# One change to the chunk stage of a two-layer decoder: nine matrix products a chunk are left out

## The chip, the cores and the metric

One core of a Trainium2 chip runs the whole program. The metric is the time of one execution in device microseconds (us); the median of several executions is compared.

## The reference, cut to what matters

Two layers of a decoder run over a prompt of 16 + 1024 positions and over 8 samples of 4 positions. Layer 0 mixes tokens by latent attention, layer 1 by RWKV-7 time mixing; each is followed by a squared-ReLU MLP. The change lies in the time mixing, which in the reference is a scan over positions:

```
def _wkv_step(S, inp):
    r, w, k, v, a, b = inp
    sa = jnp.einsum('bhvk,bhk->bhv', S, a)
    S = S * w[:, :, None, :] + sa[..., None] * b[:, :, None, :] + v[..., None] * k[:, :, None, :]
    return S, jnp.einsum('bhvk,bhk->bhv', S, r)
...
    S_T, y = lax.scan(_wkv_step, wkv0.astype(jnp.float32),
                      (tm(r), tm(decay), tm(k), tm(v), tm(-kk), tm(kk * a)))
```

There are 16 heads of 64 keys by 64 values.

## The kernel before

The program runs its stages one after the other: latent attention, MLP, the projections of the time mixing, the chunk stage, a tail of 48 positions, output projection, MLP, final norm. In the chunk stage the scan is taken in eight chunks of 128 positions. What the steps inside a chunk add to one another is a triangular system for each head; its inverse is built from 16x16 blocks up to 32, 64 and 128.

TensorE's order is written out by hand in `chunk` (line 1052). Chunk 0 and chunk 7 stand alone and chunks 1 to 6 are a loop of three rounds of two chunks (line 1135). A chunk has two halves (d = 0 and 1) of eight heads each, with these steps:
- `b_with_r` and `k_with_both` (975, 978): products of keys, masked by VectorE (line 2580).
- `level_16` (991), `level_32` (1010) and `level_64` (1028): each level is a chain of small products, where each product needs the one before it as copied out of PSUM by ScalarE or VectorE. `level_32` ends in a product by XT, after ScalarE's `take_w_32` (2061, copies of line 2064). `level_64` turns blocks (`turn`, line 451) after `take_x_32` (copies of line 2070), multiplies after `take_turned` (line 1710), multiplies once more after `take_w_64` (line 2078), and `take_x_64` (line 2082) copies the last result.
- Between a product and the one that needs it stand fillers, useful work of other parts (`turn_b_k`, `bonus_sums`, `key_sums`, `first_sums`, `before_keys`, `gates`).
- `finals` (1068): the solution, the new state for VectorE (line 2735), the outputs. In the second half of chunks 1 to 7 `turn_z` of the chunk before stands in it (eight transposes).

PSUM's eight banks are two rings of four: `ra`, drained by ScalarE, and `rv`, drained by VectorE. `bank()` of a ring waits until the next bank is drained. `narrow` (982) is a wait by itself for the result that the next product needs (`apart`, line 445), and takes the next bank.

`keep_busy` (919) is one product of the identity with 256 columns of a table in float32, which the trace shows as two instructions. It goes into the next bank of a ring without counting it as filled, so that the work behind it writes over it; nothing reads it. It stands at nine places of a chunk: in `level_16` of the second half, in `level_32`, twice in `level_64` and at the head of `finals` in both halves. At seven of these `narrow` follows at once, and in `finals` a wait for the copy of line 2082.

```
            def keep_busy(ring):

                b = ring.bank()
                mm(b[:, 0:2 * P], ident, table[:, 0:2 * P], True, True)
...
            def narrow(ring, drained):

                apart(ring.drained, ring.filled.value(min(ring.filled.n - drained, 3)))
                return ring.bank(free=True)
```

Of the kernel before, what the change touches and what calls it, by code (L numbers as in the profile page):

```python
# [18 lines left out]
P = 128  # L19
# [140 lines left out]
def program(nc, A, O):  # L160
    ctx = ExitStack()
    with ctx:
# [12 lines left out]
        table = sb("table", [P, NTABLE])  # L175
# [51 lines left out]
        ident, ones, halves, rot = tab("ident"), tab("ones"), tab("halves"), tab("rot")  # L227
# [207 lines left out]
        def _(pe):  # L435
            here = Tally(meet_s)
            ra = Fill(pe, BA, a_filled, a_drained)
            rv = Fill(pe, BV, v_filled, v_drained)
# [3 lines left out]
            def mm(out, lhsT, rhs, first, last, group=False):  # L442
                return pe.matmul(out, lhsT, rhs, start=first, stop=last, skip_group_check=group)  # L443
# [58 lines left out]
            b = rv.bank()  # L502
# [35 lines left out]
            for t in range(NQ + 1):  # L538
                w = QT if t < NQ else ND
                b = ra.bank()  # L540
# [6 lines left out]
            with pe.Fori(0, H // 2) as i:  # L547
# [13 lines left out]
                for hh in range(2):  # L561
# [3 lines left out]
                    for t0, n in [(0, 4), (4, 4), (8, 2)]:  # L565
                        b = ra.bank()
# [5 lines left out]
                    b = ra.bank()  # L572
# [6 lines left out]
                    b = ra.bank()  # L579
# [231 lines left out]
            for half in range(2):  # L811
                b = ra.bank()
# [103 lines left out]
                b = ra.bank(free=ra.filled.n - summed_at <= 3)  # L916
                ra.done(turn(b[0:w, 0:P], bonus_rows[:, 0:w], P))

            def keep_busy(ring):

                b = ring.bank()
                mm(b[:, 0:2 * P], ident, table[:, 0:2 * P], True, True)

            def gates(c, w):
                gc_b.wait(pe, c)
                for at, n in GATES:
# [64 lines left out]
            def level_16(c, d, ma, filler):  # L991

                apart(x4_b.sem, c * x4_b.per + d + 1)
                b = narrow(rv, rv.filled.n - 3)
                for j in range(8):
                    for rows, cols in diagonal(8 * d + j):
                        ins = mm(b[rows, j * 64:(j + 1) * 64], ma[rows, cols], X4[rows, j * 64:(j + 1) * 64], True, True)
                rv.done(ins)
                w4_at = rv.filled.n
                filler()  # L1000
                if d == 1:
                    keep_busy(rv)
                b = narrow(rv, w4_at)
                for j in range(8):
                    h = 8 * d + j
                    for rows, _ in diagonal(h):
                        ins = mm(b[rows, j * 32:(j + 1) * 32], W4[rows, j * 64:(j + 1) * 64], XD[rows, h * 32:(h + 1) * 32], True, True)
                rv.done(ins)

            def level_32(c, d, ma, filler):  # L1010

                apart(x5_b.sem, c * x5_b.per + d + 1)
                b = narrow(ra, ra.filled.n - 3)
                for j in range(8):
                    for rows, cols in diagonal(8 * d + j):
                        ins = mm(b[rows, j * 64:(j + 1) * 64], ma[rows, cols], X5[rows, j * 64:(j + 1) * 64], True, True)
                ra.done(ins)
                w5_at = ra.filled.n
                filler()
                xt_b.wait(pe, c, d + 1)  # L1020
                keep_busy(ra)
                b = narrow(ra, w5_at)
                for j in range(8):
                    for rows, cols in diagonal(j):
                        ins = mm(b[rows, j * 64:(j + 1) * 64], W5[rows, j * 64:(j + 1) * 64], XT[rows, cols], True, True)
                ra.done(ins)

            def level_64(d, ma, fillers):

                crossed_at = ra.filled.n  # L1030
                fillers[2]()
                keep_busy(ra)
                b = narrow(ra, crossed_at)
                for j in range(8):
                    ins = turn(b[0:64, j * 64:(j + 1) * 64], XT[0:64, j * P:j * P + 64], 64)
                ra.done(ins)
                turned_at = ra.filled.n
                fillers[0]()
                keep_busy(ra)
                b = narrow(ra, turned_at)  # L1040
                for j in range(8):
                    h = 8 * d + j
                    ins = mm(b[64:P, j * 64:(j + 1) * 64], ma[0:64, h * P + 64:(h + 1) * P], XW6[0:64, j * 64:(j + 1) * 64], True, True)
                ra.done(ins)
                w6_at = ra.filled.n
                fillers[1]()
                b = narrow(ra, w6_at)
                for j in range(8):
                    ins = mm(b[0:64, j * 64:(j + 1) * 64], XW6[64:P, j * 64:(j + 1) * 64], XT[64:P, j * P + 64:(j + 1) * P], True, True)
                ra.done(ins)  # L1050

            def chunk(c, par, nth, finish=True, prepare=True, wn=P):

                ar, v, ma = AR[par], vt[par], MA[par]

                def first_sums(d):

                    s_b.wait(pe, c)
                    b = ra.bank()
                    for k in range(4):  # L1060
                        mm(b[:, k * P:(k + 1) * P], ar[:, 4 * d + k, 0, :], Sm[:, 4 * d + k, :], k == 0, False, True)
                    for j in range(8):
                        h = 8 * d + j
                        ins = mm(b[:, j * RN:(j + 1) * RN], NR[:, j * 2 * P:j * 2 * P + P],
                                 v[:, h * RN:(h + 1) * RN], False, j == 7, True)
                    ra.done(ins)

                def finals(d, taken, stated):

                    keep_busy(ra)  # L1070
                    ra.wait_drained()
                    b = ra.bank()
                    for j in range(8):
                        ins = mm(b[:, j * RN:(j + 1) * RN], XT[:, j * P:(j + 1) * P],
                                 P1[:, j * RN:(j + 1) * RN], True, True)
                    ra.done(ins)
                    sa_at = ra.filled.n
                    taken()
                    ra.wait_drained(ra.filled.n - sa_at)

                    b = rv.bank()
                    for k in range(4):
                        ct = 4 * d + k
                        mm(b[:, k * P:(k + 1) * P], Btok[:, ct * P:(ct + 1) * P], SA[:, k * P:(k + 1) * P], True, False)
                        ins = mm(b[:, k * P:(k + 1) * P], Ktok[:, ct * P:(ct + 1) * P], v[:, ct * P:(ct + 1) * P], False, True)
                    rv.done(ins)
                    stated()

                    b = ra.bank()
                    for k in range(4):  # L1090
                        mm(b[:, k * P:(k + 1) * P], ar[:, 4 * d + k, 1, :], Sm[:, 4 * d + k, :], k == 0, False, True)
                    for j in range(8):
                        h = 8 * d + j
                        mm(b[:, j * RN:(j + 1) * RN], RR[:, j * P:(j + 1) * P], SA[:, j * RN:(j + 1) * RN], False, False, True)
                        ins = mm(b[:, j * RN:(j + 1) * RN], NR[:, j * 2 * P + P:j * 2 * P + 2 * P], v[:, h * RN:(h + 1) * RN],
                                 False, j == 7, True)
                    ra.done(ins)

                def nothing():
                    pass  # L1100

                def when(flag, f):
                    return f if flag else nothing

                r_b.wait(pe, c)
                b_with_r(0, ar)
                bk_b.wait(pe, c)
                k_with_both(0, 0, ar)
                k_with_both(0, 1, ar)
                level_16(c, 0, ma, lambda: turn_b_k(c, P))  # L1110
                level_32(c, 0, ma, lambda: bonus_sums(c, P))
                bonus_at = ra.filled.n - 1
                v_in[par].wait(pe, nth)
                level_64(0, ma, [when(prepare, lambda: key_sums(c + 1, wn)), lambda: first_sums(0), lambda: turn_bonus(P, bonus_at)])
                finals(0, when(prepare, lambda: rates(c + 1, wn, 0)), when(prepare, lambda: (rates(c + 1, wn, 1), key_scales(c + 1, wn))))

                b_with_r(1, ar)
                k_with_both(1, 0, ar)
                k_with_both(1, 1, ar)
                level_16(c, 1, ma, nothing)  # L1120
                if wn == TAIL:
                    before_keys_tail(AR[1 - par])
                elif prepare:
                    before_keys(c + 1, AR[1 - par])
                level_32(c, 1, ma, when(finish, lambda: gates(c - 1, P)))
                level_64(1, ma, [nothing, lambda: first_sums(1), nothing])
                finals(1, when(finish, lambda: turn_z(c - 1, P, Y[1 - par])), nothing)

# [1813 lines left out]
```

How the kernel before makes its waits and increments, by code:

```python
    def bank(self, free=False, ahead=0):  # L109
        n = self.filled.n + ahead
        if n >= len(self.banks) and not free:
            self.eng.wait_ge(self.drained, self.filled.value(len(self.banks) - 1 - ahead))
        return self.banks[n % len(self.banks)]
# [4 lines left out]
    def wait_drained(self, back=0):  # L119
        self.eng.wait_ge(self.drained, self.filled.value(back))
# [8 lines left out]
    def wait(self, eng, chunk, n=None):  # L130
        eng.wait_ge(self.sem, chunk * self.per + (self.per if n is None else n))
# [8 lines left out]
    def bank(self):  # L140
        self.eng.wait_ge(self.filled, self.drained.value(-1))
        return self.banks[self.drained.n % len(self.banks)]
# [12 lines left out]
    def settle(self):  # L156
        self.eng.wait_ge(self.last.sem, self.last.value())
# [268 lines left out]
        def meet(eng, here):  # L426
            here.add(eng.drain())
            here.n += 4
            eng.wait_ge(meet_s, here.n)
# [14 lines left out]
            def apart(semaphore, value):  # L445
                pe.wait_ge(semaphore, value)
                pe.sem_inc(narrow_s, 1)
# [4 lines left out]
            def norm(scratch, n):  # L453
                for at, w in PIECES:
                    sq_t.expect()
                    pe.wait_ge(sq_s, sq_t.n)
                    b = ra.bank()
                    for k in range(n):
                        ins = mm(b[:, 0:w], ones, scratch[:, k, at:at + w], k == 0, k == n - 1)
                    ra.done(ins)
# [1 line left out]
            def normed():  # L463
                norm_t.expect(3)
                pe.wait_ge(norm_s, norm_t.n)
# [1500 lines left out]
            def signal(ins, beat):  # L1967
                ins.then_inc(beat.sem, 1)
```

## Time and profile before

| | us |
|---|---|
| median of 3 runs | 3763.13 |
| lowest and highest | 3762.69, 3771.59 |
| the profiled execution's own time | 3772.5 |
| its span, first to last instruction | 3770.6 |
| PE busy (matmuls) | 3504.3 |
| PEld busy (weight loads) | 3087.3 |
| DVE, ACT, POOL busy | 1742.5, 979.5, 581.2 |

PE is TensorE's matmuls and PEld its weight loads, DVE is VectorE, ACT ScalarE, POOL GpSimd. PEclk is the share of TensorE's full clock that the throttle granted: 1.00 is 2.4 GHz and 0.50 is 1.2 GHz, the two levels that it has; a value between them is a mean over a stretch that had both. Ends of matmuls are modelled, so the starts are what to go by; a row's time in brackets is the idle time before it and what ended it.

### The profile page before, as it was taken

How to read it: one execution, taken by the hardware profiler on the slowest of the kernel's cores; microseconds unless marked ns; L12 is line 12 of the kernel's file. 1: busy time of each engine (PE TensorE's matmuls, PEld its weight loads, DVE VectorE, ACT ScalarE, POOL GpSimd, SP SyncE). 2: the span in 40 equal slices, each digit the busy share in tenths (PEclk: the TensorE clock that was granted, in tenths of full speed). 3: DMA queues.
4: the chain of work that ended last, by engine and by line, in shares of the span. 5: the costliest groups of instructions: out<-in, count | busy, mean ns of one | idle time of the engine just before them, and what ended most of it. 6: DMA issues, size and time to landing. Idle time of an engine off the chain costs nothing.

```text
span 3770.6 us, 63196 instructions
## 1 busy us (share of the span) xinstructions
PE 3504.3 (93%) x24684; PEld 3087.3 (82%) x24684; DVE 1742.5 (46%) x3227; ACT 979.5 (26%) x1800; POOL 581.2 (15%) x232
## 2 busy tenths in 40 slices
PE   9999998998999999999998588888899899999996
PEld 6667676656999999987898477777786799999996
DVE  3545453214444444454220567677521644444444
ACT  2223233502111111112221455565510211111111
POOL 0000000000111111111231122232130122222210
PEclk9999998989999999999999689999969999999998
DMA  2222112401111111021122101001150111111101
GB/s 99 56 75 59 52 52 93 164 35 46 56 44 44 44 44 44 22 75 52 50 89 84 56 13 46 24 24 33 38 184 0 56 45 44 44 44 44 44 22 46
DMA packets 151318, 206.49 MB, mean 55 GB/s; under 512 B 42542, under 2 KB 126433, under 8 KB 150786
## 3 DMA queue, kind: packets, MB, share of 16 engines
q1 hardware_dynamic: 145122, 184.55, 15.1%
q0 software_dynamic: 6048, 19.73, 1.6%
q8 instruction: 122, 2.00, 0.2%
q14 instruction: 26, 0.21, 0.0%
HBM read 173.87 MB, written 50.82 MB: 60 GB/s over the span
## 4 chain that ended last, share of the span: by engine, by line
PE 63%; issue 6%; DVE 6%; PEld 5%; ACT 2%; DMA 1%; SPq 0%; POOL 0%; ACTq 0%; PEldq 0%; DVEq 0%; POOLq 0%
PE bank L443 60%; PEld bank L443 5%; PE bank L451 2%; DVE arena L2239 1%; DVE arena L2514 1%; DVE hT L2580 1%; DVE std L2236 1%; SPq L1289 0%; DVE arena L2531 0%; ACT arena L2045 0%; DVE x_mix L2478 0%; DVE n L2239 0%; DMA arena<-arena 0%; DVE arena L2562 0%; ACT arena L1710 0%
## 5 line engine op out<-in xcount | busy, mean ns | idle before, releaser
L443 PE MATMUL bank<-arena 128*32 128x128 f32 (+18 forms) x8088 | 1156.2, 340 | 115.5 <-DVE hT L2580 26.8
L443 PEld LDWEIGHTS bank<-arena 128*128 128x128 f32 (+7 forms) x8088 | 830.6, 181 | 422.5 <-issue 133.6
L2251 DVE TENSOR_TENSOR hT<-hT,bank 128x384 f32<-128x384 f32 (+1 forms) x816 | 426.8, 526 | 524.4 <-PE bank L443 524.4
L443 PE MATMUL bank<-n_hi,up_hi 128*128 128x384 f32 (+1 forms) x1536 | 502.2, 327 | 27.2 <-DVE n_lo L2408 14.2
L443 PE MATMUL bank<-u_hi,dn_hi 128*128 128x384 f32 (+1 forms) x1536 | 501.1, 326 | 0.0
L443 PE MATMUL bank<-u_lo,dn_hi 128*128 128x384 f32 (+1 forms) x1536 | 499.9, 325 | 0.0
L443 PE MATMUL bank<-n_hi,up_lo 128*128 128x384 f32 (+1 forms) x1536 | 499.5, 325 | 0.0
L443 PE MATMUL bank<-n_lo,up_hi 128*128 128x384 f32 (+1 forms) x1536 | 499.4, 325 | 0.0
L443 PE MATMUL bank<-u_hi,dn_lo 128*128 128x384 f32 (+1 forms) x1536 | 496.1, 323 | 0.0
L1710 ACT COPY arena<-bank 128x512 f32<-128x512 f32 (+12 forms) x573 | 265.0, 497 | 881.5 <-PE bank L443 611.6
L1552 POOL TENSOR_TENSOR up_lo<-arena,up_hi 128x2048 fp32r<-128x2048 f32 x32 | 151.2, 4725 | 1604.2 <-ACT up_hi L1866 1604.2
L2432 DVE TENSOR_TENSOR arena<-arena 128x384 f32<-128x384 f32 (+1 forms) x192 | 160.8, 837 | 436.7 <-ACT arena L1882 436.7
L443 PEld LDWEIGHTS bank<-n_hi,up_hi 128*128 128x128 f32 x1536 | 289.7, 189 | 28.1 <-issue 28.1
L443 PEld LDWEIGHTS bank<-n_lo,up_hi 128*128 128x128 f32 x1536 | 290.1, 189 | 0.0
L443 PEld LDWEIGHTS bank<-n_hi,up_lo 128*128 128x128 f32 x1536 | 289.7, 189 | 0.0
L443 PEld LDWEIGHTS bank<-u_hi,dn_lo 128*128 128x128 f32 x1536 | 289.4, 188 | 0.0
L443 PEld LDWEIGHTS bank<-u_lo,dn_hi 128*128 128x128 f32 x1536 | 288.3, 188 | 0.0
L443 PEld LDWEIGHTS bank<-u_hi,dn_hi 128*128 128x128 f32 x1536 | 288.0, 187 | 0.0
L1882 ACT ACTIVATE arena<-bank 128x384 f32<-128x384 f32 (+1 forms) x192 | 89.9, 469 | 597.1 <-PE bank L443 597.1
L1552 POOL TENSOR_TENSOR dn_lo<-arena,dn_hi 128x2048 fp32r<-128x2048 f32 x32 | 147.6, 4613 | 583.2 <-ACT dn_hi L1872 583.2
L443 PE MATMUL bank<-arena,hT 64*64 64x64 f32 (+4 forms) x2486 | 191.4, 262 | 48.2 <-ACT arena L2045 25.8
L443 PEld LDWEIGHTS bank<-arena,hT 64*64 64x64 f32 (+2 forms) x2486 | 167.3, 170 | 75.4 <-issue 72.5
(201 smaller groups left out, 3888.7 us busy)
## 6 DMA issues: line engine op xcount, KB each, us to landing
arena<-in_ffn_w_up SPq DMA_DIRECT2D x32, 1024.0 KB, 6.3
arena<-in_ffn_w_down SPq DMA_DIRECT2D x32, 1024.0 KB, 8.2
arena<-past_scratch SPq DMA_DIRECT2D x32, 640.0 KB, 8.1
past_scratch<-in_cache_kv_latent SPq DMA_DIRECT2D x128, 128.0 KB, 2.4
hidden_scratch<-hT SPq DMA_DIRECT2D x1, 4288.0 KB, 13.8
past_scratch<-in_cache_k_rope SPq DMA_DIRECT2D x128, 32.0 KB, 2.1
arena<-in_rwkv_w_r SPq DMA_DIRECT2D x4, 1024.0 KB, 6.5
r_scratch<-arena POOLq DMA_DIRECT2D x8, 512.0 KB, 5.8
```

The lines of the kernel that those rows point to most:

```text
L443: return pe.matmul(out, lhsT, rhs, start=first, stop=last, skip_group_check=group)
L451: return pe.transpose(out, src, ident[0:rows, 0:rows])
L1552: lo_t.add(pool.tensor_tensor(lo[:, :, :], raw[:, :, :], hi[:, :, :].bitcast(F32), ALU.subtract))
L1710: lane.do(act.copy(dst, b if view is None else view(b)), ring.drained)
L1882: lane.do(act.activation(relu[(u_t.n - 1) % 4][:, 0:w], b[:, 0:w], ACT.Relu), ring.drained)
L2236: lane.do(dve.reciprocal(std[:, at:at + w], std[:, at:at + w]))
L2239: ins = dve.scalar_tensor_tensor(out=dst[:, k, at:at + w], in0=src[:, k, at:at + w], scalar=prm[:, k, row:row + 1], in1=std[:, at:at + w], ...
L2251: lane.do(dve.tensor_tensor(hT[:, k, at:at + w], hT[:, k, at:at + w], b[:, 0:w], ALU.add), ring.drained)
L2432: lane.do(dve.tensor_tensor(r, r, r, ALU.mult))
L2514: lane.do(dve.tensor_tensor(out, a, b, op))
L2580: lane.do(dve.tensor_tensor(dst.rearrange("p (h z w) -> p h z w", h=heads, z=2)[:, :, z, :], b[:, 0:heads * n].rearrange("p (h w) -> p h w ...
```

## The change

`keep_busy` and its five calls in the code (nine in a chunk, as four of them stand in code that both halves run) are left out. Nothing else is changed.

```
-            def keep_busy(ring):
-
-                b = ring.bank()
-                mm(b[:, 0:2 * P], ident, table[:, 0:2 * P], True, True)
-
...
                 filler()
-                if d == 1:
-                    keep_busy(rv)
                 b = narrow(rv, w4_at)
...
                 xt_b.wait(pe, c, d + 1)
-                keep_busy(ra)
                 b = narrow(ra, w5_at)
...
                 fillers[2]()
-                keep_busy(ra)
                 b = narrow(ra, crossed_at)
...
                 fillers[0]()
-                keep_busy(ra)
                 b = narrow(ra, turned_at)
...
                 def finals(d, taken, stated):
 
-                    keep_busy(ra)
                     ra.wait_drained()
```

## Rows read from the trace of the kernel before

**Rows 1.** Chain of waits in the chunk stage (2128 to 2711 us), by line.
```profile
by line: PE bank L443 63.9%; issue 9.1%; PE bank L451 4.6%; DVE arena L2514 3.7%; DVE hT L2580 3.5%; ACT arena L2045 2.5%; DVE arena L2531 2.3%; DVE arena L2562 1.6%; DVE arena L2546 1.3%; DVE hT L2611 0.9%; ACT arena L2070 0.9%; ACT arena 
```

**Rows 2.** Windows: a steady chunk, and seven chunks (us, engines busy, PEclk, DMA).
```profile
2292.08:2367.12 75.04, 65.02 (x758) 56.06 (x754) 52.06 (x86) 42.84 (x93) 20.73 (x10) 0.91 0.10 30
...
2139.22:2661.42 522.20, 453.48 (x5262) 392.84 (x5258) 360.83 (x596) 297.50 (x646) 136.20 (x66) 0.91 0.08 26
```

**Rows 3.** Instructions on the tile `table`: the products (ns least, median, longest; first, last).
```profile
L443 PE MATMUL bank<-table x144: 379/382/796, 2139.2 to 2710.5; 128*128 128x256 f32 x144
```

**Rows 4.** Timeline of PE in a steady chunk: start, us, instructions, idle time before.
```profile
2319.44 0.70 PE L443 MATMUL bank<-table 128*128 128x256 f32 x2
2322.64 1.82 PE L443 MATMUL bank<-arena,hT 64*64 64x32 f32 x32 [2.50 <-DVE hT L2611]
...
2332.13 0.59 PE L443 MATMUL bank<-table 128*128 128x256 f32 x2
2332.66 1.15 PE L443 MATMUL bank<-arena 64*64 64x64 f32 x32
2333.74 0.70 PE L443 MATMUL bank<-table 128*128 128x256 f32 x2
2334.74 0.60 PE L451 MATMUL bank<-table,arena 64*64 64x64 f32 x8 [0.30 <-ACT arena L2070]
2335.28 0.70 PE L443 MATMUL bank<-table 128*128 128x256 f32 x2
2336.11 1.11 PE L443 MATMUL bank<-arena,hT 64*64 64x64 f32 x16
...
2341.04 0.70 PE L443 MATMUL bank<-table 128*128 128x256 f32 x2
2341.78 2.00 PE L443 MATMUL bank<-arena 128*128 128x64 f32 x16
2343.61 1.04 PE L451 MATMUL bank<-table,arena 128*128 128x128 f32 x8
...
2352.57 4.59 PE L443 MATMUL bank<-arena 64*128 64x128 f32 x32 [1.58 <-issue]
...
2367.12 0.71 PE L443 MATMUL bank<-table 128*128 128x256 f32 x2
2367.76 1.15 PE L443 MATMUL bank<-arena 64*64 64x64 f32 x32
```

**Rows 5.** Timeline of PE, the first half of another chunk.
```profile
2439.63 1.22 PE L443 MATMUL bank<-table 128*128 128x256 f32 x2
2440.78 1.81 PE L443 MATMUL bank<-arena 64*64 64x64 f32 x32
...
2443.52 0.60 PE L451 MATMUL bank<-table,arena 64*64 64x64 f32 x8 [0.24 <-ACT arena L2070]
...
2445.64 0.53 PE L443 MATMUL bank<-arena,hT 64*64 64x64 f32 x6 [0.31 <-ACT arena L1710]
```

**Rows 6.** Timeline of ACT, the copy ahead of `level_32`'s last product in rows 4.
```profile
2330.43 0.74 ACT L2064 COPY arena<-bank 32x256 f32<-32x256 f32 x2 [1.19 <-PE bank L443]
```

**Rows 7.** Timeline of PE in `level_64` of chunk 0's second half.
```profile
2180.85 0.60 PE L451 MATMUL bank<-table,arena 64*64 64x64 f32 x8 [1.58 <-ACT arena L2070]
```

**Rows 8.** Windows: chunk 0's second half, and the same steps later (columns as rows 2).
```profile
2181.38:2190.76 9.38, 9.25 (x61) 8.52 (x59) 8.93 (x30) 1.75 (x3) 4.24 (x3) 0.58 0.30 112
2335.28:2341.04 5.76, 5.63 (x60) 5.05 (x58) 5.41 (x26) 1.75 (x3) 2.01 (x2) 1.00 0.67 205
2190.76:2204.31 13.55, 12.88 (x77) 12.38 (x76) 5.93 (x8) 1.17 (x2) 0.00 (x0) 0.66 0.01 1
2341.04:2352.57 11.53, 9.91 (x84) 9.27 (x83) 8.82 (x14) 3.49 (x7) 3.66 (x3) 1.00 0.24 81
...
2182.86:2199.93 17.07, 16.39 (x84) 15.61 (x83) 11.49 (x34) 2.33 (x4) 2.84 (x2) 0.50 0.17 62
...
2322.80:2329.60 6.80, 6.05 (x76) 5.69 (x75) 4.89 (x7) 3.21 (x8) 0.00 (x0) 0.50 0.01 4
```

More of the change, by code:

```diff
@@ L917, in turn_bonus @@
                 ra.done(turn(b[0:w, 0:P], bonus_rows[:, 0:w], P))
-            def keep_busy(ring):
-                b = ring.bank()
-                mm(b[:, 0:2 * P], ident, table[:, 0:2 * P], True, True)
             def gates(c, w):
@@ L1000, in level_16 @@
                 filler()
-                if d == 1:
-                    keep_busy(rv)
                 b = narrow(rv, w4_at)
@@ L1020, in level_32 @@
                 xt_b.wait(pe, c, d + 1)
-                keep_busy(ra)
                 b = narrow(ra, w5_at)
@@ L1031, in level_64 @@
                 fillers[2]()
-                keep_busy(ra)
                 b = narrow(ra, crossed_at)
@@ L1038, in level_64 @@
                 fillers[0]()
-                keep_busy(ra)
                 b = narrow(ra, turned_at)
@@ L1068, in finals @@
                 def finals(d, taken, stated):
-                    keep_busy(ra)
                     ra.wait_drained()
```

## The prediction

> **What bounds the kernel now.** I read the chain of waits first, over the chunk stage alone, since the change touches nothing else: TensorE's products hold two thirds of it, and the rest is spread over many short steps of VectorE and ScalarE [rows 1]. So the stage is one long chain that goes back and forth between the engines, and TensorE carries most of it. Then the windows of whole chunks: a chunk takes 75.0 us and seven take 522.2, of which PE is busy 453.5, at a granted clock of 0.91 [rows 2]. That clock is the second thing to see. With its two levels, 0.91 means that 2 x 0.09, some 18% of the stage, passes at 1.2 GHz.
>
> Then the products themselves: 144 instructions of 382 ns in the median, 72 pairs, from 2139 to 2711 us [rows 3]. Last, the timeline of PE around each of the nine places, where the question is whether the instruction behind the product was already allowed to start, or waited anyway.
>
> **The products that cover a wait: nothing to gain.** In `level_16` of the second half the product takes 0.70 us and PE then sits idle for 2.50 more until VectorE's line 2611 [rows 4]. Without it the wait is 3.2 us and ends when it did. In `level_64` idle time follows the first product (0.30 and 0.24 us), and after the second in the first half too (0.31 us) [rows 4, 5], each ended by ScalarE's copy. The second product of `level_64` in the second half and the one in `finals` show no idle time behind them, but the next instruction starts 0.83 and 0.74 us after the product did, against 0.53 to 0.64 where nothing is waited for [rows 4]; that too is a wait, for the copies of lines 1710 and 2082. At these places the cover that goes is the product's own, and the wait behind it sets the same start. Seven places a chunk, 56 products, cost nothing now by themselves.
>
> **The products on the path: a gain.** The two in `level_32` are different. The copy that they would cover (line 2064) ends at 2330.43 + 0.74 = 2331.17, and the product starts only at 2332.13 because the filler before it was longer [rows 4, 6]. The next product follows at 2332.66, after 0.53 us; in the first half it is 0.64 (2367.12 to 2367.76) [rows 4], and 1.15 where the clock is at 1.2 GHz (2439.63 to 2440.78) [rows 5]. Reading all sixteen in the same way: in the first half five of eight stand at the low clock, so 5 x 1.15 + 3 x 0.64 = 7.7 us; in the second half the one of chunk 0 covers a wait, which leaves 7 x 0.53 = 3.7 us (the last chunk's taken like the others). Together 11.4 us. What is late next is the copy of line 2070, which waits for the product behind and moves up with it, so I count the whole. The bounds: below, 8 us, if the low-clock ones come to be at the full clock (16 x 0.5); above, 72 x 0.7 = 50 us if every product were on the path, which rows 4 exclude for 56 of them. I take 11.4.
>
> The removed weight loads lie beside their products. The removed wait of `bank()` was for a bank that `narrow`, or the wait in `finals`, waits for anyway; no other engine waits for any of them, and no DMA moves.
>
> **What the products also do: the clock.** Rows show that the clock falls behind stretches where PE is little at work, and at which price. After the wait of 2.50 us (ended at 2322.64) it is at 0.50 from 2322.8 to 2329.6 [rows 4, 8]. This happens already and will go on. The telling place is `level_64` in the second half of chunk 0, where ScalarE was late by once and PE idled for 1.58 us behind a product [rows 7]. From 2182.9 to 2199.9, 17.1 us, the clock stood at 0.50 although PE was busy for 16.4 of them [rows 8]: what follows there are products of 64 columns behind weight loads of 128, and they did not bring it back.
>
> The price, by the same steps in a later chunk at clock 1.00: from `level_64`'s second product to that of `finals` 9.38 against 5.76 us, +3.6; from there to the next chunk's first product 13.55 against 11.53, and the later one includes a 1.58 us gap and eight transposes of 1.0 us that chunk 0 has not [rows 4, 8], so 13.55 - 8.95 = +4.6. A loss of the clock here costs from 3.6 us (back by `finals`) to 8.2 (as in chunk 0). I take 5, nearer the lower end, as from chunk 1 on the transposes stand behind `finals`, and in chunk 0 the clock came back with products of 128 columns.
>
> Now the change. Without its products `level_64` has two bare waits close together. In the second half 0.7 + 0.3 and about 0.8 us, 1.7 in the 2.4 us from 2333.7 to 2336.1 [rows 4]; in the first half 0.7 and 0.9 us in some 3 us [rows 5]. That is as much idle time as the 1.58 us that lost the clock in chunk 0. `finals` gets a bare wait of 0.7 us more, in the middle of products of 64 columns. So I expect the clock to fall there in some half-chunks, and to stay down until after `finals`. How many of the 15 (chunk 0's second half lost it already) can't be read from one execution, since the same idle time does or doesn't lose it, depending on what stands around it. Bounds: 0 and 15. I take 6: half of the seven second halves, where the waits lie closest, and a third of the eight first halves.
>
> **The sum.** 6 x 5 = 30 us lost, 11.4 won: +18.6, so 18. The profiled execution takes 3772.5 us by itself (span 3770.6), 9.4 above the median of the runs; the step is added to the median: 3763.1 + 18 = 3781 us.
>
> **The rivals.**
> 1. *The clock does not care; only the path counts.* Then the 11.4 us are won: 3752 us. For it: 56 products are short, and in every later chunk the 0.3 us gaps did no harm. Against it: chunk 0 [rows 7, 8]. It decides if no, or one, half-chunk more loses the clock. Two or three losses (10 to 15 us) leave no change, 3763 us.
> 2. *Every half-chunk loses it.* 15 x 5 - 11 = +64, 3827 us; at chunk 0's whole price 15 x 8.2 - 11 = +112. This is the forecast's mechanism at its full size, and it decides from the point where the bare waits alone suffice wherever they stand. For it speaks chunk 0's second half, where one bare wait of this size sufficed although three products stood around it; against it, the waits are split in two here.
>
> The Trainium skill's page "TensorE: Matmul & The Clock Gate", in the section "A second HAM failure mode: psum-queue depth-cycling", tells of a kernel whose engine idles so often for moments between groups of matmuls, as it cycles through PSUM banks, that its clock swings between the two levels. By that rule the second rival holds, and the sum would be its +64; the rows show one such loss in eight chunks, in which products cover these moments, and that is no contradiction.
>
> 3. *VectorE takes over.* In the second half it works on the next chunk's inverses, off the chain. If TensorE got faster there, VectorE could end last. It is busy 52 of 75 us [rows 2], so there is slack, and it could only cap the gain; it adds nothing to a loss.
>
> **How the numbers follow.** A measurement of this kernel can tell about 0.3%, 11.3 us, from no change. Forecast (four to nine losses, +9 to +34 us): 0.46, of which 0.10 lies within 0.3%. Two or three losses: 0.13, no change. First rival: 0.21; its 11.4 us lie on the border, so I give 0.12 to faster and 0.09 to the same. Second rival: 0.20, slower. So faster 0.12, same 0.32, slower 0.56. The range goes from the first rival's 3751 to 3827, where the second begins; about 0.1 lies above and little below. The forecast's own range is 3772 to 3797.
>
> **What would show it.** In the profile after: no products on `table`; `level_32`'s last product right behind the filler; the waits of rows 4 and 5 longer by the product, their ends unmoved; PEclk over the chunks below 0.91, with stretches at 0.50 that begin behind `level_64` and last through `finals`. If those stretches are absent and the time is not lower by 11 us, the reading of `level_32` is wrong; if the time falls by clearly more, so is that of the seven covered places.

## The result, and the profile after

The kernel became slower, by far more than was forecast: 3849.28 us in the median of 4 runs (3828.97 to 3858.29), against 3762.91 for the kernel before. The ratio is 1.0214, with a 95% interval from 1.0174 to 1.0254, so about 80 us (65 to 96; the two medians lie 86 apart); forecast were 18, and the range ended at 3827. The profiled execution took 3847.07 us, 74.6 more than that of before.

The line numbers used below are lower by 11 in the kernel after: line 2724 there is line 2735 before, 2059 is 2070, 2053 is 2064, 1997 is 2008, 1699 is 1710, 2071 is 2082. In the runs further down they are shifted by a few lines in the same way.

The windows view from the first to the last time that VectorE takes a new state (line 2735, sixteen times, so a stretch of fifteen half-chunks) shows the whole difference. Kernel before, then kernel after; the columns are those of rows 2.

```profile
2155.68:2715.65 559.97, 486.38 (x5643) 420.64 (x5644) 389.27 (x668) 317.32 (x699) 148.62 (x75) 0.91 0.09 27
```
```profile
2155.50:2790.67 635.17, 535.33 (x5507) 488.62 (x5508) 378.68 (x668) 317.57 (x695) 148.46 (x75) 0.76 0.08 24
...
2431.60:2435.02 3.42, 1.29 (x32) 1.06 (x27) 3.25 (x6) 2.21 (x5) 2.89 (x2) 1.00 0.21 46
2435.02:2452.08 17.06, 16.39 (x91) 15.97 (x92) 11.34 (x34) 3.51 (x6) 2.10 (x2) 0.50 0.24 84
2472.60:2476.00 3.40, 2.07 (x39) 1.77 (x40) 1.51 (x2) 2.15 (x5) 0.00 (x0) 1.00 0.00 0
2476.00:2493.00 17.00, 16.33 (x91) 15.57 (x90) 2.29 (x3) 7.58 (x16) 7.04 (x3) 0.50 0.01 2
```

The stage takes 75.2 us more, about as much as the execution. PE is busy for 49.0 us more (535.33 against 486.38) although 136 of its instructions are gone, so most of the loss is not the bare waits themselves: the work that is left runs slower. The granted clock falls from 0.91 to 0.76. With two levels a mean of 0.76 says that 2 x 0.24 of 635 us, some 305 us, passed at 1.2 GHz, against 101 before: 204 us more at the low clock, and 75.2 / 204 = 0.37 us lost for each, net of what the change wins on the path. The four lower rows are two halves in a row. In each the clock is at 1.00 through `level_64`'s first waits and then at 0.50 for 17 us, in which PE is busy for 16.3 to 16.4. Rows 8 showed one such stretch in the second half of chunk 0; now 14 of the 16 halves have one of 17 us or more: all eight second halves and six of the eight first.

The timeline of PE of the kernel after, in the first of these halves, answers rows 4 from `level_32`'s last product on.

```profile
2431.05 1.15 PE L443 MATMUL bank<-arena 64*64 64x64 f32 x32
2433.57 0.60 PE L451 MATMUL bank<-table,arena 64*64 64x64 f32 x8 [1.36 <-ACT arena L2059]
2434.93 1.86 PE L443 MATMUL bank<-arena,hT 64*64 64x64 f32 x16 [0.76 <-ACT arena L1699]
2436.72 2.07 PE L443 MATMUL bank<-arena 128*128 128x128 f32 x8
2438.59 3.51 PE L443 MATMUL bank<-std,hT 128*128 128x64 f32 x16
2442.03 1.97 PE L443 MATMUL bank<-arena 64*64 64x64 f32 x16
2444.67 3.67 PE L443 MATMUL bank<-arena 128*128 128x64 f32 x16 [0.67 <-ACT arena L2071]
2448.14 1.91 PE L451 MATMUL bank<-table,arena 128*128 128x128 f32 x8
```

The first bare wait is 1.36 us, where 1.0 (0.70 of product and 0.30 of idle time) was reckoned with. The timeline of ACT says why:

```profile
2429.25 0.74 ACT L2053 COPY arena<-bank 32x256 f32<-32x256 f32 x2 [0.97 <-PE bank L443]
2430.02 2.50 ACT L1997 COPY arena<-hT 32x512 f32<-32x512 f32 x4
2432.68 0.74 ACT L2059 COPY arena<-bank 32x256 f32<-32x256 f32 x2 [0.16 <-issue]
```

Between the two copies that the chain needs stand four copies for the next chunk, 2.50 us together. They hold the copy of line 2059 until 2432.68, and the start that PE won in `level_32` becomes a longer wait. After the two waits everything is slower: from the start at 2434.93 to that at 2444.67 are 9.74 us, where rows 4 have 5.67 (2336.11 to 2341.78).

### The profile page after: what moved, and what is told of

It reads as the page before. It is cut to its first block, busy times and chain, and to the rows that moved or that the text cites. A ratio compares the mean times of both kernels' runs of the same rounds, so it can differ in the third digit from the quotient of the medians.

```text
span 3845.2 us, 62874 instructions
## 1 busy us (share of the span) xinstructions
PE 3552.2 (92%) x24540; PEld 3157.2 (82%) x24540; DVE 1731.4 (45%) x3227; ACT 980.5 (26%) x1800; POOL 581.0 (15%) x232
## 4 chain that ended last, share of the span: by engine, by line
PE 63%; issue 5%; PEld 5%; DVE 5%; ACT 2%; DMA 1%; SPq 0%; POOL 0%; ACTq 0%; PEldq 0%; DVEq 0%; POOLq 0%
PE bank L443 61%; PEld bank L443 5%; PE bank L451 3%; DVE arena L2228 1%; DVE hT L2569 1%; DVE std L2225 0%; SPq L1278 0%; ACT arena L2034 0%; ACT arena L1699 0%; ACT arena L1997 0%; DVE x_mix L2467 0%; DVE n L2228 0%; DMA arena<-arena 0%; DVE arena L2503 0%; DVE arena L2551 0%
## 5 line engine op out<-in xcount | busy, mean ns | idle before, releaser
L443 PE MATMUL bank<-arena 128*32 128x128 f32 (+18 forms) x8088 | 1221.6, 354 | 121.3 <-ACT arena L1699 24.3
L443 PEld LDWEIGHTS bank<-arena 128*128 128x128 f32 (+7 forms) x8088 | 895.1, 194 | 423.8 <-issue 133.3
L443 PE MATMUL bank<-arena,hT 64*64 64x64 f32 (+4 forms) x2486 | 203.2, 264 | 57.8 <-ACT arena L2034 25.4
L443 PEld LDWEIGHTS bank<-arena,hT 64*64 64x64 f32 (+2 forms) x2486 | 179.2, 172 | 79.3 <-issue 75.5
L451 PE MATMUL bank<-table,arena 128*128 128x128 f32 (+5 forms) x1426 | 189.1, 277 | 55.7 <-ACT arena L2059 16.0
```

Of the source, the lines that this page charges most:

```text
L451: return pe.transpose(out, src, ident[0:rows, 0:rows])
```

## The experiments

Each run changes the kernel before, unless it says otherwise; products are left out or added, and no result is read from them. "Length" and "clock" in the table are from the windows view, from the first to the last state of line 2735, in one profiled execution; the ratio is to the kernel before on the same chip. Gains and losses in the text are worked out from the ratio, which need not be the quotient of the medians: for e2_no_l64 they differ most, 50 us by the ratio and 42 by the medians.

| run | products a chunk | median us | ratio, interval | length | clock |
|---|---|---|---|---|---|
| before | 9 | 3763 | | 560.0 | 0.91 |
| after | 0 | 3849 | 1.0214 [1.0174, 1.0254] | 635.2 | 0.76 |
| e1_no_l32 | 7 | 3753 | 0.9979 [0.9966, 0.9992] | 557.3 | 0.89 |
| e2_no_l64 | 5 | 3806 | 1.0133 [1.0109, 1.0157] | 600.8 | 0.83 |
| e3_no_finals | 7 | 3796 | 1.0093 [1.0068, 1.0119] | 587.6 | 0.85 |
| e4_no_l16 | 8 | 3765 | 1.0001 [0.9991, 1.0012] | 562.8 | 0.90 |
| e6_narrow | 9, of 32 columns | 3857 | 1.0253 [1.0233, 1.0274] | 654.2 | 0.74 |
| e7_turns | 9, as transposes | 3796 | 1.0081 [1.0061, 1.0101] | 587.8 | 0.85 |
| e10_no_l64_second | 7 | 3794 | 1.0085 [1.0068, 1.0103] | 597.6 | 0.85 |
| e11_no_l64_l32_second | 6 | 3805 | 1.0103 [1.0088, 1.0119] | 607.6 | 0.83 |
| e12_fill_alone | 8, others | 3823 | 1.0160 [1.0141, 1.0178] | 604.7 | 0.83 |
| e8_fill | 9 + 7 | 3735 | 0.9928 [0.9912, 0.9944] | 533.6 | 0.98 |
| e9_fill_no_l32 | 7 + 7 | 3757 | 0.9978 [0.9962, 0.9994] | 554.2 | 0.93 |
| e13_fill_more | 9 + 11 | 3730 | 0.9912 [0.9897, 0.9927] | 529.4 | 0.99 |

Length follows the clock throughout the table: the longer the stage, the lower its clock, with small steps out of order. Worked out as for the kernel after, a us more or less at 1.2 GHz goes with 0.3 to 0.5 us of length in every run whose clock is at least 0.05 from that of before.

### One place at a time

`level_32` alone:

```
                 xt_b.wait(pe, c, d + 1)
-                keep_busy(ra)
                 b = narrow(ra, w5_at)
```

> Only the two products of a chunk in level_32 are left out, the other seven stay. Theory (the products in level_64 hold the clock, those in level_32 are only on the path): faster by about 9 us, 7.7 in the first halves and 7 x 0.16 in the second, where ScalarE is late next with its copy of line 2070; no new long stretch at the low clock. The prediction's own step says 11.4 us faster. Rival (every product holds the clock): slower, by some 10 to 40 us, with new stretches at 0.50 of 17 us.

Faster, by 0.0021 x 3764 = 8 us (3 to 13), near the theory's 9. This is the gain on the path: the granted clock of the whole execution is the same, 0.953 in the mean of this run's 12 executions and of the 17 of before. A second half shows the earlier start given back (timeline of PE of this run):

```profile
2401.41 1.15 PE L443 MATMUL bank<-arena 64*64 64x64 f32 x32
2402.49 0.70 PE L443 MATMUL bank<-table 128*128 128x256 f32 x2
2403.91 0.60 PE L451 MATMUL bank<-table,arena 64*64 64x64 f32 x8 [0.73 <-ACT arena L2069]
```

From `level_32`'s last product to the turn are 2.50 us, against 2.08 in rows 4 (2332.66 to 2334.74): 0.42 of the 0.53 us won are lost at once. The profiled execution, at 3759 us above the median, has a stretch of 24 us at 0.50 that before has not, so "no new stretch" did not hold there.

`level_64` alone, both calls:

```
                 fillers[2]()
-                keep_busy(ra)
...
                 fillers[0]()
-                keep_busy(ra)
```

> Only the four products of a chunk in level_64 are left out, the other five stay. Theory (the bare waits of level_64 lose the clock): nearly the whole loss is back, 70 to 95 us slower than before, with 12 to 16 stretches of 17 us at 0.50 that begin in level_64. Rival (the wait at the head of finals loses it, amid products of 64 columns): within 10 us of before.

50 us slower (41 to 59). The mechanism is there, with 8 stretches of 17 us, but the size is not: six first halves lose the clock for that long, and of the second halves only those of chunks 0 and 1. So the theory that `level_64` carries nearly the whole loss fell, and the next run says what else does.

`finals` alone:

```
-                    keep_busy(ra)
                     ra.wait_drained()
```

> Only the two products of a chunk at the head of finals are left out, the other seven stay. Theory (level_64's waits lose the clock): within 10 us of before, as the bare wait is 0.7 us and its end does not move. Rival (finals' wait loses it): slower by 30 us or more, with stretches at 0.50 that begin in finals.

35 us slower: the rival. Here the bare wait is two thirds of a microsecond (timeline of PE, then windows, of this run):

```profile
2456.45 1.90 PE L443 MATMUL bank<-arena,hT 128*128 128x64 f32 x16
2458.27 1.14 PE L443 MATMUL bank<-arena 64*64 64x64 f32 x16
2460.08 10.14 PE L443 MATMUL bank<-arena 128*128 128x64 f32 x80 [0.67 <-ACT arena L2081]
```
```profile
2459.90:2466.70 6.80, 6.62 (x36) 6.28 (x37) 0.22 (x1) 2.90 (x7) 6.34 (x3) 0.50 0.01 2
```

In 13 of the 16 halves a stretch at 0.50 begins at this wait, from 0.2 us before its end to 1.6 us behind it. These stretches are shorter, 3.4 or 6.8 us mostly. In two halves the same wait kept the clock, and in the second half of chunk 0 the clock had fallen before.

`level_16` alone:

```
-                if d == 1:
-                    keep_busy(rv)
                 b = narrow(rv, w4_at)
```

> Only the product of level_16 in the second half is left out (one a chunk), the other eight stay. Theory (the 3.2 us wait there loses the clock with or without the product, and the product ends long before the wait does): within 8 us of before, and about 106 us at 0.50 in the chunk stage as before. Rival (its 0.7 us matter too, since the effects of the other three places leave some 10 us of the whole loss unexplained): 10 to 20 us slower.

No difference that the runs can tell (1.0001, so within 5 us), as the theory had it: one product in front of this long wait for VectorE neither costs nor holds anything that shows.

The four places one by one make -8 + 50 + 35 + 0 = 77 us, and all together 80, so in time they add up within their intervals. The stretches do not: without `level_64`'s products alone 8 halves have a long one, in the kernel after 14, and in these the clock falls ahead of `finals`' wait. So leaving out the other products too makes more halves lose the clock by the time of `level_64`. Which of the others does it is not shown.

### Is it the work, or the instruction?

```
-                mm(b[:, 0:2 * P], ident, table[:, 0:2 * P], True, True)
+                mm(b[:, 0:32], ident, table[:, 0:32], True, True)
```

> All nine products stand where they stood, with their waits for a bank and their weight loads, but with 32 columns in place of 256. Theory (the work that they give TensorE is what holds the clock): slower by 60 to 95 us, as with the products left out, with the same stretches of 17 us at 0.50. Rival (the instructions themselves matter: an instruction in the queue, a weight load loaded ahead, the wait for the bank): within 10 us of before.

95 us slower, at least as bad as leaving them out (the two intervals, 1.0233 to 1.0274 and 1.0174 to 1.0254, overlap). Every instruction, weight load and wait for a bank of before is there; what is missing is the columns. The rival fell: what the products give is work for TensorE.

```
-                mm(b[:, 0:2 * P], ident, table[:, 0:2 * P], True, True)
+                for i in range(2):
+                    turn(b[:, i * P:(i + 1) * P], table[:, i * P:(i + 1) * P], P)
```

```profile
2330.03 0.44 PE L451 MATMUL bank<-table 128*128 128x128 f32 x2
2331.24 0.60 PE L451 MATMUL bank<-table,arena 64*64 64x64 f32 x8 [0.77 <-ACT arena L2071]
2331.78 0.44 PE L451 MATMUL bank<-table 128*128 128x128 f32 x2
2332.61 1.11 PE L443 MATMUL bank<-arena,hT 64*64 64x64 f32 x16 [0.39 <-ACT arena L1711]
```

Each pair covers 0.44 us where a product covers 0.70, so 0.77 and 0.39 us stay idle. No first half has a stretch of 13 us or more at 0.50; six second halves have one (chunk 0's, which had one before, among them). The Trainium skill's page "TensorE: Matmul & The Clock Gate", part 4, says that the transpose mode does not count as a busy engine in the same way. This case agrees at most in part: the transposes held the clock far better than the products of 32 columns did (+30 against +95 us). Since they also cover less time, the run can't say whether they count for less.

### Which halves, and with what

```
                 fillers[2]()
-                keep_busy(ra)
+                if d == 0:
+                    keep_busy(ra)
...
                 fillers[0]()
-                keep_busy(ra)
+                if d == 0:
+                    keep_busy(ra)
```

> Only the two products of level_64 in the second halves are left out (two a chunk), the other seven stay. Theory (in the second half the wait of level_64 loses the clock only where the product of level_32 is gone too, since ScalarE's copy of line 2070 is late by itself and the wait then grows): from 0 to 15 us slower, with stretches of 17 us in chunks 0 and 1 at most. Rival (every half's level_64 loses it without its products): 20 to 35 us slower, with a stretch of 17 us in six or seven second halves.

32 us slower: the rival by its time, against what the run without all of `level_64`'s products had suggested. Second halves do lose the clock with `level_32`'s product in place, five of the seven from chunk 1 on for 13 us or more. That the same waits kept it there and lose it here stays open; the runs show only that it depends on more than the wait itself.

```
                 xt_b.wait(pe, c, d + 1)
-                keep_busy(ra)
+                if d == 0:
+                    keep_busy(ra)
```

> As the run without level_64's products in the second half, and there without level_32's too (three a chunk left out, six stay). Theory (the start that level_32 gains is given back as a longer wait for ScalarE, and that longer wait loses the clock): 20 to 45 us slower than before, with stretches of 17 us at 0.50 in six to eight second halves, and at least 15 us slower than the run that keeps level_32's product. Rival (level_32's product only delays): within 5 us of the run that keeps it, or faster than it.

(on top of the run above). 39 us slower than before, and by the ratios 7 more than the run above, though the two intervals overlap; stretches of 13 us or more stand in eight places. Both theory (at least 15 us more than that run) and rival (within 5 us of it) missed: leaving the product out saves nothing that shows, and whether it costs time on top is not told apart. The wait behind it is 1.37 us, as in the kernel after, against 0.93 in the run above:

```profile
2409.22 1.15 PE L443 MATMUL bank<-arena 64*64 64x64 f32 x32
2411.74 0.60 PE L451 MATMUL bank<-table,arena 64*64 64x64 f32 x8 [1.37 <-ACT arena L2073]
```

### The other way: more products, in the long waits

Two stretches at the low clock were there before in most chunks, behind the waits for line 2611 (2.5 us behind the product, rows 4) and for line 2045 (3.0 us, first half). Of the second, the windows and the timeline of PE of the kernel before show:

```profile
2363.77:2367.12 3.35, 2.92 (x49) 2.41 (x49) 0.93 (x1) 2.38 (x7) 0.00 (x0) 0.50 0.00 0
```
```profile
2364.20 1.97 PE L443 MATMUL bank<-arena,hT 64*64 64x64 f32 x32 [3.02 <-ACT arena L2045]
```

Four products go into each of the two waits; one of the second four stood there before, so seven a chunk are new, where the expectations below speak of eight.

```
+                for i in range(4 if d == 0 else 0):
+                    keep_busy(ra)
                 apart(x5_b.sem, c * x5_b.per + d + 1)
...
-                if d == 1:
+                for i in range(4 if d == 1 else 0):
                     keep_busy(rv)
```

> All nine products stay, and more are put where PE still waits long: four ahead of the wait for ScalarE's copies of line 2045 in the first half (a wait of 3.0 us), and four in place of one in level_16 of the second half (3.2 us). Theory (the stretches of 3.4 to 6.8 us at 0.50 behind those two waits cost as the others do, 0.3 to 0.45 us for each us): of the 106 us at 0.50 in the chunk stage of before 70 to 100 go, and the kernel is 20 to 40 us faster. Rival (what runs at 0.50 there is followed by waits for VectorE that end when they do, or eight more products end too late): within 8 us of before, or slower.

27 us faster than before, as the theory had it. The clock of the stage is 0.98, and no stretch of the low clock is longer than 3.4 us (windows, then timeline of PE, of this run):

```profile
2139.72:2673.37 533.65, 479.44 (x5747) 413.50 (x5748) 387.35 (x668) 317.15 (x699) 148.66 (x75) 0.98 0.10 28
```
```profile
2333.14 1.99 PE L443 MATMUL bank<-table 128*128 128x256 f32 x8
2336.13 1.15 PE L443 MATMUL bank<-arena,hT 64*64 64x64 f32 x32 [1.00 <-ACT arena L2047]
2337.20 0.65 PE L443 MATMUL bank<-arena 128*32 128x128 f32 x16
```

The four products end 1.0 us before the wait does, so they delay nothing; what follows runs at the full clock (1.15 us for the 32 products, where the row of before has 1.97).

The same without `level_32`'s two products (on top of the run above):

```
                 xt_b.wait(pe, c, d + 1)
-                keep_busy(ra)
                 b = narrow(ra, w5_at)
```

> As the run with eight products more in the long waits, but without the two of a chunk in level_32. Theory (both parts add up): 5 to 10 us faster than that run, and 28 to 48 us faster than before. Rival (without level_32's product the clock is lost now and then): the same as that run or slower than it.

Slower than the run above, by 22 us of the medians and (0.9978 - 0.9928) x 3763 = 19 by the ratios: the rival. The clock is back at 0.93. The edit that won 8 us beside the nine products costs some 20 here. That there is more clock to lose here is the likely reason, not shown.

The two long waits filled, and the nine products left out as in the change (on the kernel after, with `keep_busy` put back for these calls alone):

```
+                for i in range(4 if d == 0 else 0):
+                    keep_busy(ra)
                 apart(x5_b.sem, c * x5_b.per + d + 1)
...
+                for i in range(4 if d == 1 else 0):
+                    keep_busy(rv)
                 b = narrow(rv, w4_at)
```

> The nine products are left out as in the change, and only the two long waits are filled, four products each (ahead of the wait for the copies of line 2045 in the first half, and in level_16 of the second). Theory (the bare waits of level_64 and finals lose the clock by themselves): 35 to 80 us slower than before, with at least ten stretches of 13 us or more at 0.50. Rival (they lose it only because the clock has just come back from the long wait before): within 15 us of before, and few such stretches.

60 us slower than before, with nine stretches of 13 us or more, one short of the theory's ten. Five of them have a shorter low stretch ahead in the same half. Four have none: there the bare waits of `level_64` lose the clock by themselves, as here behind 27 us at the full clock (windows, then timeline of PE, of this run):

```profile
2227.00:2254.00 27.00, 21.88 (x298) 18.68 (x296) 23.73 (x31) 20.43 (x47) 8.18 (x5) 1.00 0.04 11
2254.10:2271.10 17.00, 16.20 (x89) 15.80 (x90) 11.10 (x34) 3.51 (x6) 1.43 (x2) 0.50 0.23 77
```
```profile
2252.87 0.60 PE L451 MATMUL bank<-table,arena 64*64 64x64 f32 x8 [1.47 <-ACT arena L2068]
2254.24 1.94 PE L443 MATMUL bank<-arena,hT 64*64 64x64 f32 x16 [0.76 <-ACT arena L1708]
```

Five in place of four in each long wait, and two more ahead of the next chunk's keys:

```
+                for i in range(2):
+                    keep_busy(rv)
                 if wn == TAIL:
```

> As the run with eight products more, with five in place of four in each long wait, and two more in the wait of 1.45 us ahead of the next chunk's keys in level_16 of the second half. Theory (each us at 0.50 that goes is worth 0.3 to 0.45 us, and 24 us were left): 0 to 10 us faster than that run, 25 to 40 us faster than before. Rival (the waits are full and the added products end late): up to 15 us slower than that run.

33 us faster than before; its interval overlaps that of the run with seven more, so it is not shown that the last four products are worth anything. The clock is 0.99:

```profile
2151.41:2680.85 529.44, 486.10 (x5809) 416.68 (x5810) 388.16 (x669) 317.29 (x699) 148.84 (x75) 0.99 0.10 29
```

## Why the prediction was wrong

The direction and the mechanism were right: the time goes to the low clock, which falls at the bare waits of `level_64` and lasts through `finals`, and the products on the path are a small gain against it. The size was not, and the time lies above the range.

- **How many half-chunks: the step that failed.** The prediction said 6 of 15, "half of the seven second halves, where the waits lie closest, and a third of the eight first halves". It was 13 more than before: all seven second halves and six of the eight first. The text had the evidence for more: chunk 0 lost the clock on one bare wait of this size. Discounting it because the waits are split was a choice without a row behind it.
- **`finals`.** Its bare wait of 0.7 us was named, but got no price of its own. Alone it costs 35 us (the run without its products). In the kernel after it lies, in 14 halves, inside stretches that had begun ahead of it, and its share there is not told apart.
- **The price.** 5 us for a lost half, from bounds of 3.6 and 8.2. Measured: 74.6 us net in the execution, with some 8 us won, over 13 halves, is 6.4. The forecast's 5 lay inside the bounds, and too low. Its reason, the transposes behind `finals`' first product, did not hold: the stretch from 2435.02 has them (2448.14) and lasts 17.06 us, against 17.07 in chunk 0. With the right count the prediction's price would have given 13 x 5 - 11 = 54 us.
- **`level_32`.** 11.4 us forecast, 8 (3 to 13) measured with the other products in place. "The copy of line 2070 ... moves up with it" was wrong in the second half, where ScalarE has 2.50 us of other copies first; 0.42 of 0.53 us came back as a wait. The longer wait stands in the changed kernel too; what it adds there was not isolated.
- **The seven covered products cost nothing by themselves.** Shown for `level_16`'s alone (1.0001); for the other six the runs measure this together with the clock.
- **The rivals and the range.** The second rival, every half-chunk, is close to what happened, 14 of 16. It was priced at +64 to +112 us, which holds the measured 80, and had a chance of 0.20; the range ended where it began, so none of it lay inside. The rule of the Trainium skill's page "TensorE: Matmul & The Clock Gate" that stood beside it (section "A second HAM failure mode: psum-queue depth-cycling") agrees with the trace after: moments of idle time between groups of products, 0.5 to 1.4 us each (here waits for ScalarE's copies), and a clock that swings twice in nearly every half.

What stays open: why `level_64`'s bare waits in the second half kept the clock in one run (all of its products gone) and lost it in another (those of the second half alone); which of the other products keep some halves from losing it by `level_64`; and whether a transpose counts for less than a product.

## What to carry to other kernels

Before taking out work that nobody reads, ask what the engine does in its place: if it idles between small products, the price can be the clock of what follows, here 0.37 us for each us at 1.2 GHz. Where a trace has one stretch that lost its clock, and the change repeats its cause at many places, price the case that all of them lose it: here it was 14 of 16. And the same view shows where such work is missing: filling the waits behind which the clock fell made this kernel 0.7 to 0.9% faster.

## What the runs showed of the hardware

- A busy TensorE need not get its clock back at once. The long stretches at 0.50 shown here have PE busy for 16.2 to 16.4 of 17 us by the profile, most of it in products of 64 columns. In the kernel after, the two shown ended amid products of 128 columns, but eight products of 128 columns near their start (2436.72) and the transposes in the first of them (2448.14) had not ended them.
- Behind a bare wait of 0.67 us, amid products of 64 columns, the clock fell in 13 of 16 halves and stayed in two (the run without `finals`' products); a wait of 3.0 us filled with four products for all but 1.0 us kept it.
- Products of 32 columns in the same places hold no more clock than none: 3857 against 3849 us, at a clock of 0.74 against 0.76.
